# Queries of attention built one tile ahead beside the heads, head pairs in alternate output halves, experts of the last layer by rows, and a last projection without unread context columns

## The edit

- The last layer's projection leaves out context columns that nothing reads: latent tokens alone for four column panels, and for the output gates and the query latents.
- The squares of the latents are taken by ScalarE in the projection stage, their inverse roots by GpSimd in the first mixer's stage.
- Attention first makes the keys of all tiles; gains are folded into the rotation tables and the copies out of the transposes. The queries of the first tile are made beside the keys, and those of tile j + 1 during the eight heads of tile j, a step a head (matmuls, copies, square, sum and rotation, transposes). Their inverse norm goes into the scale of the exponential.
- The products with the values take two heads at once, alternately into output partitions 0 to 63 and 64 to 127, half a pair in each head's turn; all eight heads of a tile gather in one bank and are copied out once.
- In the last layer the experts have tokens stationary and weights moving, 512 columns at a time; the hidden rows are turned in the middle instead of the outputs at the end.
- The first mixer counts its steps on fewer semaphores, with the same waits.

```diff
-            toks = [(0, 512), (512, 512), (1024, 256)]
+            fm = [(n, t0, tn) for n in range(nf) for t0, tn in
+                  ([(NCTX, 512), (NCTX + 512, 512)] if l and n in (0, 1, 4, 5) else [(0, 512), (512, 512), (1024, 256)])]
+            tm = [(n, j, c0, TM_COLS[n][1] - TM_COLS[n][0]) for n in range(nt) for j in range(NJ)
+                  for c0 in [(0, 248, 0, 0, 0, 0)[n] if l and j < JC else 0] if not (l and j < JC and n in (3, 4))]
...
+                for m, (n, t0, tn) in enumerate(fm):
+                    if m == 0 or fm[m - 1][0] != n:
+                        e.wait_ge(S(f"fm_w{n % 2}"), 16 * (l * nf // 2 + n // 2 + 1))
+                    if m >= 4:
+                        e.wait_ge(S("fm_out"), fb + m - 3)
+                    for k in range(KD):
+                        mm = e.matmul(ps[:, m % 4, 0:tn], fpan[n % 2][:, k, :], hT[:, k, t0:t0 + tn], start=k == 0, stop=k == KD - 1)
+                    mm.then_inc(S("fm_mm"), 1)
+                for m, (n, j, c0, c1) in enumerate(tm):
+                    if m == 0 or tm[m - 1][0] != n:
+                        e.wait_ge(S(f"tm_w{n % 2}"), 16 * (l * nt // 2 + n // 2 + 1))
+                    if m >= 4:
+                        e.wait_ge(S("tm_out"), tb + m - 3)
+                    for k in range(KD):
+                        mm = e.matmul(ps[:, 4 + m % 4, c0:c1], hT[:, k, j * P:(j + 1) * P], tview(n)[:, k, c0:c1], start=k == 0, stop=k == KD - 1)
+                    mm.then_inc(S("tm_mm"), 1)
...
+                for c_, (o, w) in enumerate(LATENTS):
+                    for j in range(0 if c_ or l == 0 else JC, NJ):
+                        e.wait_ge(S("tm_out"), t_end[4 + c_] - NJ + j + 1)
+                        act.step(e, e.activation(V(45328, (256,))[:, 0:w], TM[:, j, o:o + w], ACT.Square, accum_out=cs[:, c_, j:j + 1]))
...
+                if l == 0:
+                    pool.step(e, rsqrt(e, cr[:, 0, :], cs[:, 0, :], EPS * LATENTS[0][1]))
+                else:
+                    pool.step(e, rsqrt(e, cr[:, 0, JC:], cs[:, 0, JC:], EPS * LATENTS[0][1]))
+                pool.step(e, rsqrt(e, cr[:, 1, :], cs[:, 1, :], EPS * LATENTS[1][1]))
...
                 for n, (j, h) in enumerate(at):
-                    nk = NCTX if j < JC else T
                     e.wait_ge(S("at_m"), ab + n + 1)
                     if n >= 2:
                         e.wait_ge(S("at_t"), ab + n - 1)
                     for k, w in banks[n]:
                         e.activation(PB[n % 2][:, 512 * k:512 * k + w], ps[:, k, 0:w], ACT.Exp, bias=nm[:, n % 2:n % 2 + 1],
-                                     scale=DQK ** 0.5, accum_out=sm[:, n % 2, k:k + 1]).then_inc(S("at_e"), 1)
+                                     scale=rq[:, q_no(j) % 2, h:h + 1], accum_out=sm[:, n % 2, k:k + 1]).then_inc(S("at_e"), 1)
                     if n:
                         turn(e, n - 1)
+                    if j + 1 < NJ:
+                        q_copies(e, j + 1, h)
                 turn(e, len(at) - 1)
...
+            def keys_out(e, j):
+                e.wait_ge(S("la_xt"), kb + j + 1)
+                e.activation(KT[0:DQK, :, j * P:(j + 1) * P], ps[0:DQK, 6:8, :].rearrange("p b (h t) -> p (b h) t", h=4), ACT.Copy,
+                             scale=gain_col("k", j)).then_inc(S("la_xo"), 1)
...
+            def q_copies(e, j, step):
+
+                i = q_no(j)
+                if step in (1, 2):
+                    b = step - 1
+                    e.wait_ge(S("lq_mm"), 2 * i + b + 1)
+                    if b == 0 and i >= 2:
+                        e.wait_ge(S("lq_t"), 2 * (i - 1))
+                    e.activation(XQ[i % 2][:, 4 * b:4 * b + 4, :], ps[:, (7, 1)[j == jo], 0:384].rearrange("p (h q) -> p h q", h=4), ACT.Copy).then_inc(S("lq_cp"), 1)
+                    if b:
+                        e.wait_ge(S("lq_cp"), 2 * (i + 1))
+                        if i:
+                            e.wait_ge(S("lq_s"), i)
+                        e.activation(SQQ, XQ[i % 2], ACT.Square).then_inc(S("lq_sq"), 1)
+                if step in (5, 6):
+                    b = step - 5
+                    e.wait_ge(S("lq_t"), 2 * i + b + 1)
+                    if b == 0 and i - qb >= 2:
+                        e.wait_ge(S("at_s"), bb + cum[MH * (i - qb - 1)])
+                    e.activation(QT[i % 2][0:DQK, 4 * b:4 * b + 4, :], ps[0:DQK, (7, 1)[j == jo], :].rearrange("p (h t) -> p h t", h=4), ACT.Copy,
+                                 scale=gain_col("q", j)).then_inc(S("lq_o"), 1)
 
             def turn(e, n):
                 nk = NCTX if at[n][0] < JC else T
                 e.wait_ge(S("at_t"), ab + n + 1)
-                if n >= 2:
-                    e.wait_ge(S("at_o"), ab + n - 1)
-                e.activation(PT[n % 2][:, 0:nk // P, :].rearrange("p k t -> p (k t)"), flat(3, nk), ACT.Copy).then_inc(S("at_pt"), 1)
-
-            def evac(e, its):
-                for it in its:
-                    n = ib + items.index(it)
-                    e.wait_ge(S("la_xt"), n + 1)
-                    dst = (QT if it[1] == "q" else KT)[0:DQK, :, it[0] * P:(it[0] + 1) * P]
-                    e.activation(dst, ps[0:DQK, 5:7, :].rearrange("p b (h t) -> p (b h) t", h=4), ACT.Copy).then_inc(S("la_xo"), 1)
+                if n >= 4:
+                    e.wait_ge(S("at_o"), (ab + n - 4) // 2 + 1)
+                e.activation(PT[n % 4][:, 0:nk // P, :].rearrange("p k t -> p (k t)"), flat(3, nk), ACT.Copy).then_inc(S("at_pt"), 1)
...
+                def q_norm(j, step):
+                    if step == 3:
+                        i = q_no(j)
+                        e.wait_ge(S("lq_s"), i + 1)
+                        if i - qb >= 2:
+                            e.wait_ge(S("at_e"), bb + cum[MH * (i - qb - 1)])
+                            e.wait_ge(S("at_m"), ab + MH * (i - qb - 1))
+                        r = rq[:, i % 2]
+                        ins = rsqrt(e, r, sq, EPS * DQK)
+                        pool.step(e, ins)
+                        e.tensor_scalar(r, r, DQK ** 0.5, None, ALU.mult).then_inc(S("lq_r"), 1)
...
+                def q_turn(j, step):
+                    i = q_no(j)
+                    if step == 3:
+                        e.wait_ge(S("lq_sq"), i + 1)
+                        if i:
+                            e.wait_ge(S("lq_r"), i)
+                        e.tensor_reduce(sq, SQQ, AX.X, ALU.add).then_inc(S("lq_s"), 1)
+                        if j >= JC:
+                            rope(e, XQ[i % 2], RTQ, "q", j).then_inc(S("lq_x"), 1)
+                        else:
+                            e.engine_nop().then_inc(S("lq_x"), 1)
...
-                for n, (j, w) in enumerate(items):
-                    X = buf((j, w))
-                    e.wait_ge(S("la_sq"), ib + n + 1)
-                    e.tensor_reduce(sx, SQ, AX.X, ALU.add).then_inc(S("la_s"), 1)
-                    dve.step(e, e.tensor_tensor(X, X, gains[w].unsqueeze(1).broadcast_to([P, MH, DQK]), ALU.mult))
+                    n, X = kb + j, XK[j % 2]
-                    e.wait_ge(S("la_r"), ib + n + 1)
+                        dve.step(e, rope(e, X, RTK, "k", j))
+                    e.wait_ge(S("la_r"), n + 1)
                     e.tensor_tensor(X, X, rx.unsqueeze(2).broadcast_to([P, MH, DQK]), ALU.mult).then_inc(S("la_x"), 1)
+                    if j >= 2:
+                        q_turn(jo, j - 2)
...
-                def head_out(n):
-                    j, h = at[n]
-                    if h % 2:
-                        e.wait_ge(S("at_o"), ab + n + 1)
-                        y = TM[:, j, 256 + P * (h // 2):256 + P * (h // 2) + P]
-                        e.tensor_copy(y, ps[:, 6 + (n // 2) % 2, 0:P]).then_inc(S("at_y"), 1)
+                def heads_out(q):
+                    e.wait_ge(S("at_o"), ab // 2 + 4 * (q + 1))
+                    e.tensor_copy(TM[:, at[MH * q][0], 256:768], ps[:, 6, :]).then_inc(S("at_y"), 1)
...
-                    e.tensor_scalar(nm[:, b:b + 1], top, -(DQK ** 0.5), None, ALU.mult).then_inc(S("at_m"), 1)
+                    if h == 0:
+                        e.wait_ge(S("lq_r"), q_no(j) + 1)
+                    e.tensor_scalar(nm[:, b:b + 1], top, rq[:, q_no(j) % 2, h:h + 1], -1.0, ALU.mult, ALU.mult).then_inc(S("at_m"), 1)
                     scale(n)
-                    if n >= 2:
-                        head_out(n - 2)
-                head_out(len(at) - 1)
+                    if j + 1 < NJ:
+                        q_turn(j + 1, h)
+                    if n >= MH and h == 3:
+                        heads_out(n // MH - 1)
+                heads_out(len(at) // MH - 1)
...
+                def q_mm(j, step):
+
+                    i = q_no(j)
+                    bank = (7, 1)[j == jo]
+                    if step in (0, 1):
+                        if step == 0:
+                            if j == jo + 1:
+                                e.wait_ge(S("la_xo"), kb + NJ)
+                            elif j > jo:
```

(163 more changed lines are left out.)

293 lines of the change are left out of this document (140 added, 153 removed).

## What the kernel has to compute

```python
for layer in range(DEPTH):
    need_ctx = layer < DEPTH - 1
    ...
    y_ctx, y_lat = _token_mixers(hc, hl, rope, lb_all[layer], p, need_ctx)
    x = x + g1 * y_lat
    x = x + g2 * _expert_choice_ffn(_rms(x, norm2_g[layer]) * (1.0 + sc2) + sh2, ...)
    ...

def _mla_q(cq, p, rope):                       # 8 heads of 96 = 64 + 32 with rotation
    q = (_rms(cq, p['mla_q_norm_g']) @ p['mla_w_uq']).reshape(b, n, MLA_HEADS, MLA_DQK)
    q = _rms(q, p['mla_q_qk_g']).transpose(0, 2, 1, 3)
    return q if rope is None else _axial_rope(q, rope)

def _attend(q, k, v):
    s = jnp.einsum('bhqd,bhkd->bhqk', q, k).astype(jnp.float32) * (MLA_DQK ** -0.5)
    pr = jax.nn.softmax(s, axis=-1).astype(v.dtype)
    return jnp.einsum('bhqk,bhkd->bhqd', pr, v)

def _expert_choice_ffn(h, router_w, w_gate, w_up, w_down):   # 16 experts, n/8 tokens each
    ...
    hid = jax.nn.silu(jnp.einsum('becd,edf->becf', xs, w_gate)) * jnp.einsum('becd,edf->becf', xs, w_up)
    out = jnp.einsum('becf,efd->becd', hid, w_down) * gate[..., None].astype(h.dtype)
    return jnp.zeros_like(h).at[bidx, idx].add(out)
```

## Baseline

| | before |
|---|---|
| median of 3 | 5155.61 us (5154.36 to 5162.36) |
| profiled execution | 5153.16 us, span 5151.4 us |
| TensorE matmul busy | 4402.4 us, 85% |
| VectorE / ScalarE / GpSimd busy | 32% / 20% / 12% |
| DMA | 582.92 MB, mean 113 GB/s |
| granted TensorE clock, mean | 0.884 |

### Profiler output for the unedited kernel

How to read it: one execution, slowest core, us unless ns; L and a number is a source line. 1 busy time by engine, 2 the same in 40 slices (tenths; PEclk the granted TensorE clock), 3 DMA queues, 4 the chain that set the end, 5 groups by cost and what they waited for, 6 DMA issues and landing times. The chain is left out here.

```text
span 5151.4 us, 64175 instructions
## 1 busy us (share of the span) xinstructions
PE 4402.4 (85%) x26604; PEld 3562.7 (69%) x26604; DVE 1646.5 (32%) x3267; ACT 1028.3 (20%) x2268; POOL 634.6 (12%) x691
## 2 busy tenths in 40 slices
PE   7799668679988779999997799658699983799998
PEld 1468558557753259999997468558467741799998
DVE  0001666565531601111111101556655514211111
ACT  1100121345530201111111200131455501011111
POOL 1000325420000001100010000326400000000000
PEclk9899656789999889999999899655789996899999
DMA  6110000000012667677774111000000024688885
GB/s 231 47 41 23 2 1 1 12 1 1 1 58 90 226 220 239 225 248 238 242 237 138 47 34 30 2 2 1 12 1 1 1 98 172 211 295 295 305 295 204
DMA packets 310109, 582.92 MB, mean 113 GB/s; under 512 B 28968, under 2 KB 63784, under 8 KB 309928
## 3 DMA queue, kind: packets, MB, share of 16 engines
q1 hardware_dynamic: 299184, 542.76, 30.2%
q0 software_dynamic: 10752, 37.75, 3.4%
HBM read 542.64 MB, written 37.85 MB: 113 GB/s over the span
## 5 line engine op out<-in xcount | busy, mean ns | idle before, releaser
L1766 PE MATMUL ps<-arena 128*128 128x160 f32 (+1 forms) x8192 | 1023.1, 288 | 6.5 <-DVE arena L1817 6.5
L1766 PEld LDWEIGHTS ps<-arena 128*128 128x128 f32 x8192 | 1019.4, 192 | 7.2 <-issue 7.0
L1781 PE MATMUL ps<-arena 128*128 128x160 f32 (+1 forms) x4096 | 516.9, 288 | 1.5 <-issue 1.5
L1781 PEld LDWEIGHTS ps<-arena 128*128 128x128 f32 x4096 | 510.2, 191 | 4.5 <-issue 1.9
L406 PE MATMUL ps<-arena 128*128 128x256 f32 (+2 forms) x1920 | 393.4, 368 | 0.0
L406 PEld LDWEIGHTS ps<-arena 128*128 128x128 f32 x1920 | 347.7, 190 | 45.7
L396 PE MATMUL ps<-arena 128*128 128x512 f32 (+1 forms) x960 | 348.8, 526 | 27.5 <-DMA arena<-in_w_in 27.5
L1825 DVE TENSOR_TENSOR arena<-arena,ps 128x160 f32<-128x160 f32 (+1 forms) x256 | 78.0, 305 | 899.9 <-ACT arena L1803 899.9
L1417 PE MATMUL ps<-arena 96*128 96x512 f32 (+1 forms) x800 | 328.0, 545 | 12.2 <-ACT arena L1252 10.0
L1104 PE MATMUL ps<-arena 64*128 64x64 f32 (+1 forms) x2160 | 222.9, 398 | 125.9 <-POOL arena L872 97.4
L1431 PE MATMUL ps<-arena 128*64 128x128 f32 x2624 | 319.1, 276 | 0.3
(11 more groups left out here) (279 smaller groups left out, 4544.3 us busy)
## 6 DMA issues: line engine op xcount, KB each, us to landing
arena<-in_ex_w_gate SPq DMA_DIRECT2D x64, 2048.0 KB, 8.0
arena<-in_ex_w_up SPq DMA_DIRECT2D x64, 2048.0 KB, 12.9
arena<-in_ex_w_down SPq DMA_DIRECT2D x64, 2048.0 KB, 8.9
arena<-in_ada_w SPq DMA_DIRECT2D x24, 2048.0 KB, 8.0
arena<-in_w_in SPq DMA_DIRECT2D x20, 512.0 KB, 5.0
arena<-in_w_out SPq DMA_DIRECT2D x2, 4096.0 KB, 12.8
arena<-xres SPq DMA_DIRECT2D x4, 2048.0 KB, 8.6
xnd<-arena SPq DMA_DIRECT2D x4, 2048.0 KB, 6.6
```

Of the source, the lines that this page charges most:

```text
L1766: mm = e.matmul(ps[:, 3 + f % 3, 256 * n:256 * n + tw], w[:, k, f * P:(f + 1) * P], XT[:, k, 0:tw], start=k == 0, stop=k == KD - 1)
L1781: mm = e.matmul(ps[:, 6 + d % 2, 0:tw], wd[:, k, d * P:(d + 1) * P], HD[:, k, 0:tw], start=k == 0, stop=k == KD - 1)
```

## A guess before measuring

TensorE bounds projection, attention and experts; the round VectorE, GpSimd, ScalarE bounds preparation. Savings 124 + 35 + 31 + 40 = 230 us gave 4926 us; predicted 4930 us, range 4885 to 5040.

## On the chip

New time over old: 0.9706, so faster.

| | before | after |
|---|---|---|
| median | 5156.85 us (5154.36 to 5162.36) | 5005.81 us (5004.99 to 5007.54) |
| ratio | | 0.9706, 95% interval 0.9689 to 0.9723 |
| span of the profiled execution | 5151.4 us | 5003.2 us |
| TensorE matmul busy | 4402.4 us | 4205.2 us |
| granted TensorE clock, mean | 0.884 | 0.878 |

The kernel is 151 us (2.9%) faster. Landmarks on the timelines split the 148 us of the spans by stage: mostly first matmuls of TensorE (first scores, first matmul of the output projection, and so on); the preparation begins with the first instruction of the stage on ScalarE (before) or VectorE (after), and layer 0's experts end with the first transpose of layer 1.

The account below looks back on a forecast made before the run.

Parts of the forecast that it names:

- Preparation, forecast -124 us: Query and key preparation, both layers: with keys alone, squares and root sums done earlier, 65 us each, minus 124 us.
- Overlap of the two halves: Attention values: alternating heads' matmuls on two 64-column array halves overlap, about 1.2 us a head; chance 6 in 10.
- Attention, forecast -35 us: Attention, 128 heads: with overlap, a head's period falls from 5.77 to 5.5 us, 35 us saved.
- the round that takes over from TensorE: Attention, if values overlap: VectorE to ScalarE sets the period, 5.5 us a head with 0.4 us of query work.
- Projection and last experts, forecast -31 and -40: Layer 1: fewer projection columns, minus 31 us; experts with 512-column matmuls, minus 2.4 us each, with the tail minus 40.
- Without overlap: Attention case: the moved query work adds 58 us; 137 us saved in all, 5019 us.
- The strongest way to slower: Attention query steps stall three engines 2 us a head (256 us), experts' saving undone: about 5210 us; slower 0.03.
- the longer activation chain of the experts: Layer 1 experts, part of the slower case: this chain lies open and undoes the experts' saving of 40 us.

## Looking back

### Why the prediction was right, and where its steps missed

The prediction gave 4930 us, 4885 to 5040, and 95% for faster; 5005.81 us lies inside. Its sum had 230 us saved and 151 came. Two of its terms were mis-sized by much, one of them with the wrong sign, two by a little, and one was missing. That missing one, 29 us saved where nothing was forecast, is luck: without it the kernel would have taken about 5035 us, barely inside the range.

**The main cause of the gain** is work taken out of stages in which it stood open: 89 us from making most queries, and the squares of the latents, outside the preparation (130.7 to 81.0 us in layer 0, 122.9 to 83.5 in layer 1), 35 us from the last layer's experts by rows, 28 us from the context columns left out of the last projection, and 29 us from grouping the transposes of layer 0's experts; attention proper gave 35 us back. With the experts put back by columns the kernel took 36 us more, with the transposes put back in the old order 35 us more; the preparation and the projection are read from the two traces and were not undone by themselves.

**Preparation, forecast -124 us, measured -89.** The step said that with keys alone the stage takes 65 us, and that is about right: with the queries moved behind the keys, the keys were through after 66.7 and 66.4 us. The step left out that the first tile's queries stay in the stage. They cost about 12 us when made by themselves behind the last key, and 14 to 17 beside the keys: TensorE takes its instructions in order and waits for ScalarE's copy of the first query half before it makes the next keys (1.58 us in layer 1), its matmuls then run at the lower clock, and VectorE once waited 7.9 us for the next square. With the queries moved behind the keys layer 1's preparation fell from 83.5 to 78.4 us, while the kernel's time (4997.9 us) could not be told from the changed one's. The granted clock of this stretch is also only 0.73 to 0.77; before it was 0.79 to 0.81. Where it is at the lower of the two levels, 1.2 GHz, four instructions of 512 columns take 3.8 us instead of 1.9. TensorE is busy 56 to 59% of the stretch, in short bursts, as it was before; why the clock is lower than before was not tested, but with the queries behind the keys it was 0.81 in layer 1.

**Overlap of the two halves, held at 6 in 10: it is there.** The values went from 2.33 to 1.25 us a head. With one head a turn they took 2.33 us again and the kernel 47 us more; with five products of each head in a turn 1.95 us and 16 us more. The Trainium skill says in TensorE: Matmul & The Clock Gate, section "Why this matters for your kernels", that outputs placed in distinct column groups run concurrently, with a factor of 2.38 for three tiles of 32 columns; the factor here, for two tiles of 64 columns in float32, is 1.87.

**Attention, forecast -35 us, measured +35.** The step that failed is the size of the round that takes over from TensorE. The prediction saw rightly that the round of VectorE, ScalarE and VectorE again is closed and had only 0.44 us of waits for TensorE. It gave it 5.5 us a head, query work on VectorE included; the heads over all keys took 5.9 us on the average (5.77 before). What it left out is the largest part: it priced the round with the old exponential. The new one reads its scale from memory, and each took 0.78 us instead of 0.69, the negated maximum 0.22 instead of 0.15: 0.34 us a head. With a constant scale (another softmax temperature) a plain head took 5.15 us instead of 5.49, and the kernel 4969.23 us, 37 us less. The Trainium skill, ScalarE: Activation LUTs, section "What ACT_TABLE_LOAD costs", says that each pointer operand of 128 by 1 adds about 93 ns to an activation; the traces agree, 0.09 us. The query work on VectorE was priced about right, at 0.4 us a head: with the copy of the outputs it is 2.8 us in one head of eight, 8.27 instead of 5.49 us, which is 0.35. The terms themselves (5.77 - 0.44 - 0.3 + 0.4) give 5.43 us and not 5.5, and the copy of 0.3 us stood in every second head only; both slips are small beside the exponential.

Two more parts were not foreseen. Query matmuls on TensorE show by 0.34 us in one head of each tile, so a tile takes 47.0 us where 8 x 5.77 = 46.2 was before. And the relieved TensorE waits: in six of the sixteen tiles the granted clock fell to 1.2 GHz behind the head of 8.27 us, in which TensorE had stood still for 1.56 and 1.46 us, and such a tile took 1.3 to 1.6 us more, some 9 us in all. With five products of each head in a turn the waits in that head were shorter (1.03 and 0.79 us), with one head a turn shorter still (0.65 and 0.41 us), and in neither run a tile behind a layer's first had such a fall. Together the 128 heads over all keys took 21 us more than before. Layer 0 has 16 short heads over the context as well, for which no price was put: from first scores to the first latent head they went from about 36 to 47 us. The rest of the 35, 2 us, lies mainly behind layer 1's last head.

**Projection and last experts, forecast -31 and -40, measured -28 and -35.** The prices by columns were right (instructions of 512 columns take 0.43 us, 41.2 us of matmuls an expert, forecast 41.0). In the projection 32 instructions keep 16 of their 264 columns. They took 0.112 us each at the full clock, no less than instructions of 128 columns take, and in the stretch behind their start the granted clock was 0.50 for 6.8 us, which cost about 3 us. In an expert the turning did not go, as the prediction had it: eight transposes of hidden rows stand where eight of outputs stood. What went is 1.85 us of matmuls and 0.3 us of waits, 2.16 us in all where 2.4 was forecast. The middle, in which ScalarE and VectorE work for 1.35 us, costs TensorE 0.1 us an expert, as it turns rows and tokens meanwhile. The transfers held, with a share of 0.90.

**Layer 0's experts, forecast nothing, measured -29.** The transposes were also put into another order; the list of changes leaves that out and the prediction did not price it. Eight alternating pairs of a 128-row and a 32-row transpose took 3.41 us and have 16 changes between the two kinds; grouped they took 1.57 us and have 2. That is 1.84 us / 14 = 0.13 us a change, in each of 16 experts. With the old order put back the stretch was 28.6 us longer. The 32-row transposes also have 32 moving columns instead of 128, and no run separates the two. Changing the columns of the stationary operand alone, between 128 and 32, cost nothing, 1.80 us in either order. The Trainium skill says in TensorEngine Tiling (Array Packing), section "Key Properties", that changing the tiling mode, and not just the tile, drains TensorE; the 128-row and 32-row pairs agree with it, and between stationary operands of 128 and of 32 columns no such time shows.

**The rivals.** Without overlap the prediction gave 5019 us; the run with one head a turn took 5053. The strongest way to slower, a stall of 2 us in every head, did not come: the query work added 2.8 us in one head of eight and 0.34 in another, and some 9 us in all by way of the clock. (Its price of about 5210 us comes to 5222 by the prediction's own terms: 5156 - 124 - 35 - 31 + 256.) Nor did the longer activation chain of the experts lie open, as said above.

### What to carry to other kernels

When an engine that sets the pace is relieved, price the next round by the instructions of the new kernel, not the old: here a factor folded into the exponential "for free" took 37 us, since it sat three times a head in a closed round. Look also at the granted clock of the relieved engine, where it now has to wait. Before counting a moved piece of work as gone, ask what of it has to stay as the first one, and which in-order engine it makes wait. And group transposes of 128-row and of 32-row operands: here the changes between them cost 29 us, with the same arithmetic.

### What the hardware showed unexpectedly

- Two float32 matmuls with 64 columns of weights, into output partitions 0 to 63 and 64 to 127, overlap almost fully when they alternate: 20 instructions of 128 moving columns in 1.25 us, 2.33 us when they don't meet.
- A change between transposes of 128 rows and of 32 rows (and 32 moving columns) cost TensorE 0.13 us; a change between 128 and 32 columns of the stationary operand cost nothing that shows.
- TensorE's granted clock fell to 1.2 GHz for 6.8 us behind the head of 8.27 us in six of sixteen tiles. It also fell to that level, for 3.4 or 6.8 us, some 3 us after the first of 32 instructions of 16 moving columns in the last projection; that happened in the changed kernel and in all six kernels made from it.
- Instructions of 16 moving columns took 0.112 us each, as those of 128 do.
- An exponential over 512 columns took 0.09 us more with its scale in memory (0.78 against 0.69 us).
- Float32 weights cost the same moving as stationary once they are wide: 0.429 us for an instruction of 512 columns against 4 x 0.112 us; all that the rows won in the matmuls is the 5 ns that each 128-column instruction has over its columns.
